# A table of slots for attention's jobs and weight splits, two low parts on VectorE, and idle transposes in the opening

## The edit

- The slots at which lam, lam_out, dt, dt_end, dt_sums, q_turn, conv, c_taps, c_gate and the heads' jobs fall due come from tables. Against before: dt 1 (was 2), dt_end 2, 4, 9 (was 3, 4, 9), dt_sums 14 (was 12), q_turn 3 (was 2), conv 3 (was 6), c_gate 9 (was 7); heads 1 and 3 make their second scores at 4 (was 3); head 2 makes its first scores at 1, second at 2, values at 9 (was 1, 3, 7).
- For the slots in a table the number of splits ahead of the jobs and behind them is given by the table; other slots go on as before.
- The low part of the very first half chunk is made by VectorE, not by GpSimd. In VectorE's order it stands ahead of the low part of the first block of u.
- TensorE makes 10 transposes whose result nobody reads before its first step, and 8 more right after the transposes of the first block of x. They write to the second PSUM half of the projections.

```diff
@@ -63,8 +63,11 @@
 
 PIECES = ((0, 348), (348, 694), (694, L))
 SPLITS_FIRST = ("C", "gc")
-CONV_AT, C_TAPS_AT = 6, 3
+JOBS_AT = {"lam": 2, "lam_out": 4, "dt": 1, "dt_end0": 2, "dt_end1": 4, "dt_end2": 9, "dt_sums": 14, "q_turn": 3, "conv": 3, "c_taps": 3, "c_gate": 9, "conv_turn": 1}
+HEAD_AT = {0: (1, 3, 4, 6, 7, 8, 10), 1: (1, 4, 4, 6, 7, 8, 10), 2: (1, 2, 4, 6, 9, 8, 10), 3: (1, 4, 4, 6, 7, 8, 10)}
+SPLITS_IN = {16: (1, 1), 18: (0, 1), 23: (1, 0), 24: (0, 2), 25: (1, 1), 27: (0, 0), 30: (0, 1), 31: (0, 1), 33: (0, 0), 34: (1, 0), 36: (0, 1), 37: (0, 0), 39: (0, 1), 40: (0, 1), 41: (0, 3), 42: (0, 2), 43: (2, 0), 44: (0, 2), 46: (0, 1), 48: (2, 0), 49: (0, 1), 50: (0, 0)}
 SPLITS = 2
+BUSY = (10, 8)
 RAWS = 4
 
 RAWS_LATE = 5
@@ -146,9 +149,9 @@
 
         self.due.setdefault(self.slot + slots, []).extend(jobs)
 
-    def splits(self):
-
-        for _ in range(SPLITS):
+    def splits(self, times=SPLITS):
+
+        for _ in range(times):
             if self.split >= self.limit:
                 break
             kind, n = self.chunks[self.split][0]
@@ -173,8 +176,8 @@
         last = conv == (len(TILES) - 1, len(PIECES) - 1)
         late = {("cb", HEADS - 1): (0,), ("turn_x", (HEADS - 1, 1)): (3, 4)}
         jobs = self.due.pop(self.slot, [])
-        if splits_first:
-            self.splits()
+        ahead, behind = SPLITS_IN.get(self.slot, (SPLITS, 0) if splits_first else (0, SPLITS))
+        self.splits(ahead)
         if conv:
             self.add("tap_0", conv)
         for piece in gates:
@@ -196,8 +199,7 @@
             self.to_gate = None
             for job in jobs:
                 self.add(*job)
-        if not splits_first:
-            self.splits()
+        self.splits(behind)
         self.slot += 1
 
     def piece(self, kind, n, part, holder, last, conv=None, projected=False):
@@ -289,18 +291,19 @@
             s.splits()
     s.limit = len(s.chunks)
     s.add("real_load")
-    s.at(2, ("lam", 0))
-    s.at(4, ("lam_out", 0))
+    s.at(JOBS_AT["lam"], ("lam", 0))
+    s.at(JOBS_AT["lam_out"], ("lam_out", 0))
     for b in range(CH):
         s.piece("V", 1, b, ("unit", 1), b == CH - 1)
-    for slots, job in ((2, ("dt", 0)), (3, ("dt_end", 0)), (4, ("dt_end", 1)), (9, ("dt_end", 2)), (12, ("dt_sums", 0))):
-        s.at(slots, job)
-    s.at(2, ("q_turn", 0))
+    for at, job in (("dt", ("dt", 0)), ("dt_end0", ("dt_end", 0)), ("dt_end1", ("dt_end", 1)), ("dt_end2", ("dt_end", 2)),
+                    ("dt_sums", ("dt_sums", 0)), ("q_turn", ("q_turn", 0))):
+        s.at(JOBS_AT[at], job)
     for kind, n in MAIN[2:]:
         if kind == "K":
-            jobs = [(1, ("scores", (n, 0))), (3, ("scores", (n, 1))), (4, ("mix", n)), (6, ("turn_a", n)), (7, ("values", n))]
+            at = HEAD_AT[n]
+            jobs = [(at[0], ("scores", (n, 0))), (at[1], ("scores", (n, 1))), (at[2], ("mix", n)), (at[3], ("turn_a", n)), (at[4], ("values", n))]
             if n == HEADS - 1:
-                jobs += [(8, ("o_mean", 0)), (10, ("attn_turn", 0))]
+                jobs += [(at[5], ("o_mean", 0)), (at[6], ("attn_turn", 0))]
             s.tile(kind, n, jobs)
         elif kind in ("x", "B"):
             jobs = []
@@ -315,12 +318,12 @@
             s.tile(kind, n, jobs)
         else:
             if (kind, n) == ("ch", 1):
-                s.at(CONV_AT, ("conv", 0))
+                s.at(JOBS_AT["conv"], ("conv", 0))
             if (kind, n) == ("C", 1):
-                s.at(C_TAPS_AT, ("c_taps", 0))
-                s.at(7, ("c_gate", 0))
+                s.at(JOBS_AT["c_taps"], ("c_taps", 0))
+                s.at(JOBS_AT["c_gate"], ("c_gate", 0))
             if (kind, n) == ("cb", 1):
-                s.at(1, ("conv_turn", 0))
+                s.at(JOBS_AT["conv_turn"], ("conv_turn", 0))
             s.unit(kind, n)
     assert not s.due and s.split == len(s.chunks), s.due
     s.add("late_load")
@@ -586,7 +589,7 @@
             (which, n), half = CHUNKS[c]
             if which == "tile":
                 return tile_lo, n + 1
-            return unit_lo, 2 if n == 0 else 2 * n + half + 1
+            return unit_lo, 2 * n + half + 1
 
         def raw_count(c):
 
@@ -678,12 +681,7 @@
                 return eng.tensor_tensor(to, of, m_half[0:n, 0:of.shape[1]], ALU.pow)
 
             for step, a in STEPS:
-                if step == "split" and a == 0:
-
-                    raw, hi, lo = chunk_views(a)
-                    eng.wait_ge(unit_hi, 1)
-                    eng.tensor_tensor(lo, raw, hi.bitcast(F32), ALU.subtract).then_inc(unit_lo, 1)
-                elif step == "x_mean":
+                if step == "x_mean":
                     n = rows_of(X_ORDER[a])
                     eng.wait_ge(x_ms, a + 1)
                     power(rs[0:n, a:a + 1], ms[0:n, a:a + 1], n).then_inc(x_rs, 1)
@@ -914,9 +912,7 @@
                 if step == "split":
                     (which, n), half = CHUNKS[a]
                     raw, hi, lo = chunk_views(a)
-                    if a == 0:
-                        pass
-                    elif which == "tile":
+                    if which == "tile":
                         eng.wait_ge(tile_hi, n + 1)
                         eng.tensor_tensor(lo, raw, hi.bitcast(F32), ALU.subtract).then_inc(tile_lo, 1)
                     else:
@@ -1248,6 +1244,12 @@
             def turn(dst, src, n=P):
                 return eng.transpose(dst, src, ident[0:n, 0:n])
 
+            def keep_busy(times):
+
+                for _ in range(times):
+                    turn(pb[1][:, 0:P], tri[:, :])
+
+            keep_busy(BUSY[0])
             for step, a in STEPS:
                 for part in parts_of(step, a):
                     if step == "out":
@@ -1268,6 +1270,8 @@
                             eng.wait_ge(x_n, 1)
                         ins = turn(u_ps[a % 2][:, k * P:k * P + n], x_buf[X_HOME[a]][0:n, k * P:(k + 1) * P], n)
                     ins.then_inc(x_tr, 1)
+                    if a == 0:
+                        keep_busy(BUSY[1])
                 elif step == "lam_out":
                     eng.wait_ge(norm_ok, 2)
                     eng.wait_ge(lam_row, 1)
```

## The program it belongs to

```python
u = rmsnorm(h, norm_w[layer])                 # h: 16 meta tokens + 1024 tokens, width 1024
proj = jnp.einsum('bld,de->ble', u, w_in[layer])
(q, k, v, g_attn, c_b, c_c, c_h, g_conv, z, xbc, dt) = jnp.split(proj, IN_SPLIT_POINTS, axis=-1)
y_attn = diff_attention_branch(q, k, v, attn_lambda[layer], attn_norm_w[layer], layer) * jax.nn.silu(g_attn)
y_conv = short_conv_branch(c_b, c_c, c_h, sconv_w[layer]) * jax.nn.silu(g_conv)
y_ssm = ssd_branch(z, xbc, dt, ssm_conv_w[layer], ssm_conv_b[layer], ssm_a_log[layer],
                   ssm_dt_bias[layer], ssm_d[layer], ssm_norm_w[layer])
h = h + jnp.einsum('ble,ed->bld', jnp.concatenate([y_attn, y_conv, y_ssm], axis=-1), w_out[layer])
return rmsnorm(h, final_norm_w)[:, N_META:]
```

## The kernel as it stood

| | us |
|---|---|
| time, median of 3 runs (lowest, highest) | 415.24 (414.95, 415.3) |
| the profiled execution: its own time | 415.19 |
| the profiled execution: span of the slowest core | 413.5 |
| spans of the 8 cores | 412.5 to 413.5 |
| TensorE busy (2668 matmuls) | 394.3 (95%) |
| VectorE busy | 284.3 (69%) |
| ScalarE busy | 199.9 (48%) |
| GpSimd busy | 15.6 (4%) |
| TensorE busy in 0 to 10 us, 10 to 20 us | 4.94, 9.35 |
| TensorE busy in the ten windows of 10 us from 90 to 190 us, summed | 94.3 |
| VectorE busy in the same ten windows, summed | 72.7 |

### Profiler output for the unedited kernel

The page is one execution under the profiler, slowest core; times in us unless marked ns, Lnnn a source line. Parts: engine busy times, 40 slices in busy tenths (PEclk is TensorE's granted clock), DMA queues, the critical chain, the costliest instruction groups (busy, mean ns, idle before and its releaser), DMA issues.

```text
span 413.5 us, 6771 instructions; the slowest of 8 cores (412.5 to 413.5 us)
## 1 busy us (share of the span) xinstructions
PE 394.3 (95%) x2668; PEld 375.8 (91%) x2668; DVE 284.3 (69%) x510; ACT 199.9 (48%) x359; POOL 15.6 (4%) x32
## 2 busy tenths in 40 slices
PE   5999999989999998999999999999999999999993
PEld 2899999989989998999999999999999999998772
DVE  3777350587866747779678774788459796679784
ACT  3666421573616453452565433664146554354672
POOL 3311000000000000000000000100001000000010
PEclk9999999999999999999999999999999999999998
DMA  7942570461623507056015110131105135128941
GB/s 213 322 141 59 130 172 2 119 193 49 182 71 101 154 3 202 2 154 152 0 52 153 52 51 2 53 101 52 51 2 151 54 95 161 51 61 254 294 156 51
DMA packets 12594, 44.62 MB, mean 108 GB/s; under 512 B 1666, under 2 KB 1667, under 8 KB 12564
## 3 DMA queue, kind: packets, MB, share of 16 engines
q1 hardware_dynamic: 12564, 44.21, 36.7%
HBM read 43.68 MB, written 0.52 MB: 107 GB/s over the span
## 4 chain that ended last, share of the span: by engine, by line
PE 74%; DVE 14%; issue 6%; ACT 4%; DMA 2%; POOL 1%; POOLq 0%; ACTq 0%; DVEq 0%
PE ps L1299 13%; PE ps L1301 13%; PE ps L1300 13%; PE ps L1249 6%; DVE n_lo L924 5%; PE ps L1359 3%; PE ps L1361 3%; PE ps L1360 3%; PE ps L1442 3%; ACT n_hi L716 2%; PE ps L1350 2%; PE ps L1345 2%; PE ps L1353 2%; DVE ps L1058 2%; PE ps L1394 1%
## 5 line engine op out<-in xcount | busy, mean ns | idle before, releaser
L1299 PE MATMUL ps<-u_hl,t_hi 128*128 128x346 f32 (+1 forms) x384 | 126.0, 328 | 2.5 <-DVE k_flat L1030 1.4
L1301 PE MATMUL ps<-u_hl,t_lo 128*128 128x346 f32 (+1 forms) x384 | 123.4, 321 | 0.0
L1300 PE MATMUL ps<-u_hl,t_hi 128*128 128x346 f32 (+1 forms) x384 | 123.3, 321 | 0.0
L1299 PEld LDWEIGHTS ps<-u_hl,t_hi 128*128 128x128 f32 x384 | 72.2, 188 | 3.8 <-DVE k_flat L1030 1.7
L1128 DVE SCALAR_TENSOR_TENSOR region<-region,par 128x346 f32<-128x346 f32 (+1 forms) x108 | 62.4, 578 | 15.9 <-ACT region L846 13.3
L1300 PEld LDWEIGHTS ps<-u_hl,t_hi 128*128 128x128 f32 x384 | 72.2, 188 | 0.1
L1301 PEld LDWEIGHTS ps<-u_hl,t_lo 128*128 128x128 f32 x384 | 72.2, 188 | 0.0
L924 DVE TENSOR_TENSOR n_lo<-raw_w,n_hi 128x1024 fp32r<-128x1024 f32 (+1 forms) x47 | 57.6, 1251 | 12.7 <-ACT n_hi L716 12.7
L796 ACT COPY region<-ps 128x346 f32<-128x346 f32 (+1 forms) x36 | 16.2, 450 | 84.1 <-PE ps L1301 84.1
L716 ACT CAST n_hi<-raw_w 128x1024 fp32r<-128x1024 f32 (+1 forms) x48 | 48.6, 1052 | 4.2 <-PE ps L1485 2.2
L1359 PE MATMUL ps<-n_hi,u_hl 128*128 128x256 f32 (+2 forms) x168 | 48.2, 287 | 1.1 <-DVE n_lo L924 1.1
(11 more groups left out here) (218 smaller groups left out, 587.2 us busy)
## 6 DMA issues: line engine op xcount, KB each, us to landing
raw_w<-w_chunks SPq DMA_DIRECT2D x54, 512.0 KB, 4.6
region<-seq SPq DMA_DIRECT2D x8, 512.0 KB, 10.1
raw_w<-in_w_out SPq DMA_DIRECT2D x8, 512.0 KB, 5.1
region<-in_w_out SPq DMA_DIRECT2D x8, 512.0 KB, 6.3
raw_w<-w_wide SPq DMA_DIRECT2D x2, 544.0 KB, 13.6
gates<-seq SPq DMA_DIRECT2D x1, 512.0 KB, 8.1
convs<-in_final_norm_w SPq DMA_DIRECT2D x1, 512.0 KB, 9.0
out<-convs SPq DMA_DIRECT2D x2, 256.0 KB, 2.5
```

The costliest lines, as they stand in the source:

```text
L1299: eng.matmul(dst[:, 0:cb - ca], hi, u_hi[:, k, ca:cb], start=k == 0, stop=False)
L1300: eng.matmul(dst[:, 0:cb - ca], hi, u_lo[:, k, ca:cb], start=False, stop=False)
L1301: ins = eng.matmul(dst[:, 0:cb - ca], lo, u_hi[:, k, ca:cb], start=False, stop=k == KD - 1)
```

## Measured

New time over old: 0.984, so faster.

The changed kernel takes 409.0 us (median of 4 runs, 408.86 to 409.27) against 415.27 us (414.95 to 417.18): a ratio of 0.984, 95% interval 0.9821 to 0.986, 6.3 us less. The profiled execution has a span of 407.2 us on its slowest core, and the cores stand closer together: 406.7 to 407.2 us, where they were at 412.5 to 413.5 us.

A forecast was written before the change was run, and what follows sets the result against it. The prediction took TensorE, busy for 394.3 of 413.5 us, as the bound. From 415.24 us it took 2.3 us for the attention stage and 0.2 us for the opening: 412.7 us, range 410.6 to 415.5 us.

The forecast's parts named there:

- how much of the idle time would come back: Attention stage, ten 10 us windows from 90 us: 2.3 us of TensorE's 5.7 us idle time taken back.
- The mechanism named: Attention stage: VectorE makes two low parts in a row, 2.27 us, before the K evacuation; TensorE waits 1.5 and 1.4 us.
- The pair near 160 us: Two low parts in a row on VectorE, 2.27 us, ahead of the K evacuation that gives back the PSUM half.
- the moved jobs: Attention stage: the table moves the dt, convolution and gate jobs to slots other than those of K pieces; no separate size.
- The opening: First 20 us: idle transposes save about 1 us of TensorE's time, but only about 0.2 us is gained.
- The swallowing: Opening: VectorE makes both low parts in order, so TensorE waits on u's about 2 us later; gain mostly lost.
- a granted clock of 1.00 beside the slow transposes: Opening: eight transposes take 1.97 us, and 1.03 us a little later, at a granted clock of 1.00 in both windows.
- The estimate of 1.25 us for a low part on VectorE by itself: Opening: two low parts of about 1.25 us each on VectorE in order, about half of the overlapped one.
- The way to a slower kernel that was named: Later projection waits for its low part, loads start later, u's late low part costs 1 us: near 416.6 us; slower 0.16.
- the gain lasts to the end: After the attention stage: what is gained in front should last, as the rest is TensorE work without gaps.

## Looking back

### Why the prediction was wrong

The direction was right, but 412.7 us with a range of 410.6 to 415.5 us was forecast and 409.0 us was measured. **The main cause of the outcome is the attention stage: from the first matmul of the first K tile to the transposes of attention's output, the same 840 matmuls took 119.40 us instead of 125.38 us, 5.98 of the 6.3 us.** The new order of VectorE's work no longer holds up the evacuations and copies that give TensorE its PSUM back; TensorE's idle time in the stage fell from 5.71 us to 1.16 us.

**The step that failed: how much of the idle time would come back.** The prediction found 5.7 us of idle TensorE in the stage and took 2.3 us back, on the ground that VectorE, busy for nearly 80% of the time there, can't lose all its collisions. The rows it had give 73% (72.7 of 100 us), and no row priced the 2.3 us. 4.55 us of idle time went, and they were worth 5.98 us. The share of busy time didn't decide it: VectorE is as busy in the stage as before (92.33 us against 92.23 us). What counts is whether each evacuation is done before its PSUM half is wanted: of the nine stalls of the kernel before, seven are gone, one shrank from 1.07 us to 0.46 us and one (0.62 us) stayed.

**The same step missed that a stall costs more than it shows.** In the kernel before:

```profile
160.17 0.32 PE L1301 MATMUL ps<-u_hl,t_lo 128*128 128x346 f32 x1
161.90 0.43 PE L1299 MATMUL ps<-u_hl,t_hi 128*128 128x346 f32 x1 [1.41 <-DVE k_flat L1030]
162.17 0.32 PE L1300 MATMUL ps<-u_hl,t_hi 128*128 128x346 f32 x1
```

The last matmul ahead of the stall of 1.41 us started at 160.17 us and the next at 161.90 us, 1.73 us apart, where 0.16 us is the pace; and the one behind it came after 0.27 us. Together that is 1.68 us lost for 1.41 us shown. The surcharge isn't fixed: with only the convolution put back, a stall of 2.27 us cost 2.39 us on the cores that kept their clock.

**The mechanism named was a part of it.** It was said that two low parts in a row, ahead of K's evacuation, cause the waits and that the table of splits removes them. With that table alone the kernel took 414.34 us (ratio 0.9979); with the table of jobs alone 412.2 us (0.9931). The pair near 160 us, on which the prediction rested its reading, isn't even broken up in the changed kernel: two low parts in a row, 2.36 us from 153.75 us, still stand right ahead of the same evacuation, which is now done at 157.2 us, before TensorE wants it. The whole change with only the short convolution back in its old slot took 412.7 us instead of 409.0 us, with a stall of 2.27 us near 158 us that isn't there otherwise; with only dt and q's job back it took 410.26 us. So the larger share that can be assigned belongs to the jobs. But 2.15 us of the stage's 5.98 us came with neither table alone (3.12 us with the jobs', 0.71 us with the splits'): near 160 us the convolution and the splits stood in the way of the same evacuation, and with either moved alone 1.70 us or 1.86 us (0.90 + 0.96) of waiting stayed, of 1.80 us before. Both tables without the changed opening were not run, so part of it may be the opening's. The prediction spoke of the moved jobs in one sentence and gave them no price of their own.

**The opening was forecast to give 0.2 us, since VectorE would swallow what TensorE gains.** The swallowing is right. What it read as a granted clock of 1.00 beside the slow transposes was no reading: on that core the trace's record of the clock begins only at 17.1 us, behind them. The second block's transposes fell from 1.97 us to 1.04 us, and TensorE then waited for the low part of u, 1.6 us where about 2 us were forecast; the last low part was done at 16.07 us, not near 16.5 us. The first K tile began 0.27 us earlier on the slowest cores of the two kernels, but by the median of the eight at 79.30 us in both. Put alone on the kernel before, the opening didn't save the 0.2 us but cost about 1 us (416.27 us, ratio 1.0026, 1.0014 to 1.0038); what it is worth beside the tables wasn't measured. The estimate of 1.25 us for a low part on VectorE by itself was right (1.23 and 1.21 us). The overlapped pair had taken 2.38 us on GpSimd and 2.56 us on VectorE, VectorE's from 13.72 to 16.28 us, while GpSimd's ended at 15.19 us. By the Trainium skill, page "SBUF — State Buffer", section "SBUF: two separate sides", an instruction of VectorE with two SBUF inputs and one of GpSimd that reads SBUF exclude each other on a shared port pair, each for its whole length. The trace fits: VectorE ended 1.09 us after GpSimd, which is near the 1.2 us that it needs alone.

**The way to a slower kernel that was named** (splits put off, a projection waiting for its low part) didn't happen: the stall of 0.71 us of that kind, near 183 us, went too. That the gain lasts to the end was right: from the transposes of attention's output to the end it is 208.45 us before and 208.40 us after.

### What to carry to other kernels

List each stall of the binding engine with the instruction that ended it, follow that engine's queue back to the job that stood in front, and price the stalls one by one; the busy share of the helping engine didn't give the price here. Where two jobs stand ahead of one evacuation, moving either alone may give nothing, so judge a table of slots as a whole. A long job belongs in a slot behind which the next evacuation has slack: here an evacuation that was done about 0.5 us ahead of its use cost nothing, and 3.2 us of VectorE's work three slots later, in front of it, cost 3.7 us (412.7 against 409.0 us), some 1.5 us of it through the clock that fell behind the stall.

### What the runs showed of the hardware

- A stall can cost twice. With only the convolution put back in its old slot, TensorE stalled 2.3 us on all eight cores. On six of them the granted clock then fell to 0.50 (1.2 GHz, from 2.4 GHz): in the 2 us from 162 us core 5 started eight matmuls and core 0, whose clock didn't fall, sixteen. The stage took 123.3 us instead of 121.8 us. The Trainium skill, page "TensorE: Matmul & The Clock Gate", section "What's actually happening", says that a gate passes fewer pulses to the array depending on how busy it has been; the trace agrees on the two levels and on the idle time ahead of the fall, and that two cores with the same stall kept the full clock shows that the stall alone doesn't decide it. The kernel before had this on cores 0 and 2; the windows of core 2 are below: a stall falls into the first, the clock into the second. In the profiled execution of the changed kernel no core's clock falls in the stage, which takes 119.4 us on every core (124.4 to 125.8 us before).

The columns are the window, busy us and instructions of PE, PEld, DVE, ACT and POOL, granted clock, DMA share, GB/s:

```profile
90.00:95.00 5.00, 3.47 (x25) 3.18 (x23) 4.74 (x10) 1.24 (x3) 0.00 (x0) 0.92 0.30 105
95.00:100.00 5.00, 5.00 (x33) 5.00 (x31) 3.49 (x10) 1.50 (x4) 0.00 (x0) 0.74 0.00 0
```

- The first transposes ran at half their later pace (1.97 us for eight against 1.04 us) in windows whose granted clock is given as 1.00. The trace's record of the clock begins only at 17.1 us in the kernel before (core 7) and at 11.3 us in the changed one (core 1), and the 1.00 given for earlier time is no record. The pace doubles at about these points: in the kernel before, four matmuls of 256 columns took 1.05 us at 15.72 us and eight took 1.10 us at 17.74 us. By the median of the eight cores the record begins at 15.9 us before and 11.1 us after, so with the idle transposes the full pace came about 5 us earlier. In the first microseconds of this case the durations tell the pace, and the granted clock doesn't.

```profile
15.72 1.05 PE L1338 MATMUL ps<-n_hi,u_hl 128*128 128x256 f32 x4
...
17.74 1.10 PE L1345 MATMUL ps<-n_hi,u_hl 128*128 128x256 f32 x8
```

- What TensorE gains ahead of a stall can be lost in it, since the end of the stall is set by VectorE's queue. With the opening alone, the first K tile began 0.13 us earlier (79.17 against 79.30 us, medians of the cores) and the transposes of attention's output no earlier (204.75 us in both).
